# Storing normed rows with their columns dealt out, so that gathers and transposes read neighbouring columns

### What is the reference?

```python
h = rmsnorm(x, ln_ffn)
lg = h @ w_rg + b_rg                      # 4 groups
le = h @ w_re + b_re                      # 16 experts, 4 to a group
# top-1 group, then the top-2 experts in it: gate[..., e]
for e in range(16):
    y = (silu(h @ w_eg[e]) * (h @ w_eu[e])) @ w_ed[e]      # 1024 -> 512 -> 1024
    out = out + gate[..., e:e + 1] * y
```

### What does the change do?

The norm writes column q * 8 + k of a row to place k * 128 + q, so that a block of 128 neighbouring places holds every eighth column. The scattered and reloaded rows inherit that order. The router's weights are loaded in it, and the one-hot gather and the transposes of expert rows take neighbouring places. The transposes for the router and its products are written as before.

```diff
-                pool.dma_start(wr[:, :, 0:NG], flat("w_router_group").rearrange("(k p) n -> p k n", p=P)
+                pool.dma_start(wr[:, :, 0:NG], flat("w_router_group").rearrange("(p k) n -> p k n", p=P)
...
-                pool.dma_start(wr[:, :, NG:], flat("w_router_expert").rearrange("(k p) n -> p k n", p=P)
+                pool.dma_start(wr[:, :, NG:], flat("w_router_expert").rearrange("(p k) n -> p k n", p=P)
...
+            def dealt_rows(t):
+
+                dve.wait_ge(s_r, NT + t + 1)
+                dealt = lambda a: a.rearrange("p (q k) -> p k q", k=KD)
+                return ve.scalar_tensor_tensor(out=h2[:, t].rearrange("p (k q) -> p k q", k=KD), in0=dealt(x[:, t]),
+                                               scalar=rr[:, NT + t:NT + t + 1], in1=dealt(lnb[:, :]),
+                                               op0=ALU.mult, op1=ALU.mult)
...
-                norm_rows(NT + t, h2[:, t]).then_inc(s_hn, 1)
+                dealt_rows(t).then_inc(s_hn, 1)
...
-                    ins = pe.matmul(bank[4 + k // 4][:, (k % 4) * P:(k % 4 + 1) * P], h2[:, t, k::KD],
+                    ins = pe.matmul(bank[4 + k // 4][:, (k % 4) * P:(k % 4 + 1) * P], h2[:, t, k * P:(k + 1) * P],
                                     oh[:, t], start=t == 0 and k % 4 == 0, stop=t == NT - 1, skip_group_check=True)
...
-                        ins = pe.transpose(bank[4 + half][:, q * P:(q + 1) * P], xe[:, par, 4 * half + q::KD], ident[:, :])
+                        ins = pe.transpose(bank[4 + half][:, q * P:(q + 1) * P],
+                                           xe[:, par, (4 * half + q) * P:(4 * half + q + 1) * P], ident[:, :])
```

More of the change, by code:

```diff
@@ L2116, in _ @@
                     for k in range(KD):
-                        ins = pe.transpose(bank[4 + k // 4][:, (k % 4) * P:(k % 4 + 1) * P], xe[:, 0, k::KD],
+                        ins = pe.transpose(bank[4 + k // 4][:, (k % 4) * P:(k % 4 + 1) * P], xe[:, 0, k * P:(k + 1) * P],
                                            ident[:, :])
```

### Where does the old version spend its time?

How to read it: one execution, slowest core, us unless ns; L and a number is a source line. 1 busy time by engine, 2 the same in 40 slices (tenths; PEclk the granted TensorE clock), 3 DMA queues, 4 the chain that set the end, 5 groups by cost and what they waited for, 6 DMA issues and landing times.

```text
span 950.0 us, 14702 instructions
## 1 busy us (share of the span) xinstructions
PE 887.1 (93%) x5287; PEld 772.9 (81%) x5287; DVE 586.7 (62%) x757; ACT 446.7 (47%) x652; POOL 108.1 (11%) x169
## 2 busy tenths in 40 slices
PE   5999999899899999999999998999999999983898
PEld 3778888788799998999878896888888888872686
DVE  5567455865434353233434646989989989984752
ACT  5412444333233333222412426888888888872431
POOL 3445620000000000000001040000000000003400
PEclk9999999999999999999999998999999999996799
DMA  9024794120455664633200579999999999996311
GB/s 313 1 89 127 224 293 115 34 78 12 133 160 179 193 186 130 199 97 109 89 23 1 210 280 394 341 409 409 413 411 412 412 411 412 412 334 205 116 45 56
DMA packets 97074, 201.09 MB, mean 212 GB/s; under 512 B 6670, under 2 KB 44206, under 8 KB 97024
## 3 DMA queue, kind: packets, MB, share of 16 engines
q1 hardware_dynamic: 88384, 170.32, 49.7%
q0 software_dynamic: 8640, 30.09, 9.3%
HBM read 173.08 MB, written 27.30 MB: 211 GB/s over the span
## 4 chain that ended last, share of the span: by engine, by line
PE 89%; DVE 5%; issue 2%; ACT 2%; POOL 1%; DMA 1%; POOLq 0%; DVEq 0%; ACTq 0%
PE bank L451 25%; PE bank L453 25%; PE bank L452 25%; PE bank L1704 2%; PE bank L2033 2%; PE bank L1871 1%; PE bank L2050 1%; PE bank L1818 1%; PE bank L1913 1%; PE bank L1983 1%; PE bank L1887 1%; ACT whi L403 1%; DVE wlo L407 1%; PE bank L2073 1%; PE bank L1831 1%
## 5 line engine op out<-in xcount | busy, mean ns | idle before, releaser
L407 DVE TENSOR_TENSOR wlo<-raw,whi 128x1024 fp32r<-128x1024 f32 (+1 forms) x266 | 309.0, 1189 | 125.5 <-ACT whi L403 121.1
L403 ACT ACTIVATE whi<-raw 128x1024 fp32r<-128x1024 f32 (+1 forms) x266 | 269.6, 1033 | 151.6 <-PE bank L453 139.8
L451 PE MATMUL bank<-hh,whi 128*128 128x320 f32 x448 | 142.4, 318 | 0.0
L453 PE MATMUL bank<-hl,whi 128*128 128x320 f32 x448 | 138.7, 310 | 0.0
L452 PE MATMUL bank<-hh,wlo 128*128 128x320 f32 x448 | 138.7, 310 | 0.0
L451 PE MATMUL bank<-whi,hh 128*128 128x512 f32 x280 | 114.0, 407 | 8.1 <-DVE hl L1162 5.9
L453 PE MATMUL bank<-wlo,hh 128*128 128x512 f32 x280 | 111.1, 397 | 0.0
L452 PE MATMUL bank<-whi,hl 128*128 128x512 f32 x280 | 111.0, 396 | 0.0
L451 PE MATMUL bank<-whi,xh 128*128 128x512 f32 x256 | 102.4, 400 | 4.2 <-issue 4.2
L453 PE MATMUL bank<-wlo,xh 128*128 128x512 f32 x256 | 100.9, 394 | 0.0
L452 PE MATMUL bank<-whi,xl 128*128 128x512 f32 x256 | 100.8, 394 | 0.0
(11 more groups left out here) (251 smaller groups left out, 1315.6 us busy)
## 6 DMA issues: line engine op xcount, KB each, us to landing
raw<-in_w_exp_gate SPq DMA_DIRECT2D x64, 512.0 KB, 7.8
raw<-in_w_exp_up SPq DMA_DIRECT2D x64, 512.0 KB, 9.3
raw<-in_w_exp_down SPq DMA_DIRECT2D x64, 512.0 KB, 9.0
raw<-in_w_in SPq DMA_DIRECT2D x40, 512.0 KB, 6.2
moe_rows<-zero POOLq DMA_DIRECT2D x16, 512.0 KB, 13.1
kc<-in_cache_k SPq DMA_DIRECT2D x16, 512.0 KB, 5.3
vc<-in_cache_v SPq DMA_DIRECT2D x8, 1024.0 KB, 5.2
moe_out<-y POOLq DMA_DIRECT2D x16, 512.0 KB, 6.8
```

The costliest lines, as they stand in the source:

```text
L403: nc.scalar.activation(part(whi[:, u.slot], short), part(raws[u.raw], short), ACT.Copy).then_inc(s_hi, 1)
L407: nc.vector.tensor_tensor(out=part(wlo[:, u.slot], short), in0=part(raws[u.raw], short), in1=part(whi[:, u.slot], short).bitcast(F32), op= ...
L451: pe.matmul(out, a_hi, b_hi, start=first, stop=False, skip_group_check=True)
L453: return pe.matmul(out, a_hi, b_lo, start=False, stop=last, skip_group_check=True)
```

### How fast was the old version?

| | us |
|---|---|
| median of 3 runs (947.8 to 954.7) | 949.83 |
| the profiled execution's own time | 951.68 |
| its span | 950.0 |
| TensorE busy in the span | 887.1 (93%) |
| TensorE weight load busy | 772.9 |
| VectorE busy | 586.7 |
| ScalarE busy | 446.7 |
| GpSimd busy | 108.1 |

### What did the forecast say?

The prediction took TensorE to bound the kernel where the change acts. Its terms, 10.3 for the gather + 0.3 for later transposes - 2.5 for the fetch wait, sum to 8.1 us gained; forecast 941.5 us, range 937 to 947.

### Faster or slower?

Run time went down by 0.73%.

The changed kernel took 945.46 us (median of 20 runs, 941.53 to 948.08); the kernel before, measured beside it, took 952.6 us (20 runs; the 949.83 us given above was the median of its first three). The ratio is 0.9927, with a 95% interval of 0.9919 to 0.9936: 7.1 us, or 0.7%, faster. The profiled run of the changed kernel took 948.08 us, the slowest of its 20, so the two profiles differ by less (950.0 and 946.4 us of span).

What follows compares the result with a forecast made beforehand.

Steps and rivals of the forecast that it cites:

- The stride is what slows the gather: Expert 0's one-hot gather on TensorE: without the eight-element stride, 18.93 us falls to about 8.6, so 10.3 us leave the chain.
- The doubt, that loading and 128 moving columns simply add up: Strongest way to miss: in the gather, full fp32 loading and moving add up, not the stride; some 2 us gained, time 948.
- The later transposes are worth little although their loads are as strided: Transposes of later experts' rows: 0.89 us per eight while strided, so neighbouring columns give only 0.02 us x 15 = 0.3 us.
- The fetch of expert 1's rows binds instead, and costs 2.5 us: The fetch then waits for GpSimd's scatter, comes about 2 us sooner while TensorE comes 10 us sooner; loss 2.5 us.
- this slack: The 4.24 us stall after expert 1's transposes was said to hold some slack, because ScalarE was still splitting weights.
- The dealt norm is off the chain: The norm writing the new column order may cost VectorE more, but off the chain; no term in the sum.

### Why was the prediction right?

The main cause of the 7.1 us: the one-hot gather of expert 0's rows, which stood whole on TensorE's path, fell from 19.0 to 9.0 us, because its stationary operand is no longer read with a stride of eight elements (32 bytes). With that one operand strided again and all else of the change kept, the kernel took 952.99 us, no faster than before the change (952.6 us). About 3 us of the 10 were given back at once, in a wait for the next expert's rows and at the low clock behind it: with these rows fetched from elsewhere, without the wait, the first product of expert 1 came 2.9 us sooner.

The sum, term by term, from the traces, between the first transposes of h2 and the last ones of expert rows. The two traces differ ahead of and behind this stretch too, by 0.9 and 2.6 us the other way, so that its 7.15 us meet the measured 7.1 us in part by luck. TensorE reaches the transposes of expert 1's rows at 577.26 us before and at 573.76 - 4.62 = 569.14 us after the change.

| | predicted | measured |
|---|---|---|
| gather | 10.3 | 19.01 - 9.02 = 9.99 |
| norm longer, on the path | 0 | 41.43 - 42.22 = -0.79 |
| gather's end to the transposes of expert 1 | 0 | 13.86 - 14.01 = -0.15 |
| from there to expert 1's first product | -2.5 | 5.29 - 8.04 = -2.75 |
| first product of expert 1 to the last transposes | 0.3 | 245.45 - 244.60 = 0.85 |
| sum | 8.1 | 7.15 |

The row of -0.15 is one of counting: before, the transposes are counted from their start, 0.23 us after the start of the product ahead of them, and after the change from that product's end, 0.39 us after its start. Counted alike it is 0.01, and the row below it -2.91.

- *The stride is what slows the gather, and with neighbouring columns its 80 instructions take some 108 ns each.* Right. Their weight loads went from 335 to 192 ns, which is what the router's product with unstrided operands takes, and the instructions from 237 to 9.02 / 80 = 113 ns apart. The Trainium skill, SBUF — State Buffer, section "Door 1: The DMA port swizzle", says in a note that SBUF has lines of 16 bytes and that every access that crosses to a new line pays a penalty. The rows agree for TensorE's loads and for VectorE at 32 bytes; they agree at 16 bytes as well, where the loads of the transposed hidden rows (every fourth element) take 204 ns against 140 ns. The same note of the Trainium skill goes on that four fp32 are how far one can stride for free; read as a stride of four elements, these 204 ns speak against it.
- *The doubt, that loading and 128 moving columns simply add up.* It falls: with 128 moving columns and neighbouring weights the gather runs nearly at the pace of the router's products with 20 (113 and 107 ns).
- *The later transposes are worth little although their loads are as strided.* Right in kind. With those strided alone the kernel took 946.65 us, and a group of eight 0.89 for 0.87 us: most of their slow loads hides behind the product ahead. The term of 0.3 us was too small: by the traces they are worth 0.6 us.
- *The fetch of expert 1's rows binds instead, and costs 2.5 us.* Right in kind, and right in size (2.75 us) by luck, since two errors cancel. The first: the fetch was to come 2 us sooner and came 1.4 us later (65.88 for 64.45 us from the first transposes). The two weight loads that TensorE's earlier end lets go are queued into the scatter and lengthen it: with both cut to an eighth, the way from the scatter's first descriptor to the fetch was 17.8 and not 20.9 us. The second: the stall behind these transposes had more slack than the prediction took it to have. In the run with the cut loads the fetch came 1.6 us sooner than before the change (62.82 us), nearly as forecast, and nothing was lost: 5.14 us from where TensorE reaches the transposes to the first product of expert 1 (569.33 - 1.20 to 573.27), for 5.29 us before. The prediction saw this slack and gave ScalarE's splits as its cause. They ended at 578.83 us; it was VectorE's, up to 581.25 us, that stood ahead of the rows.
- A part of the 2.75 us was in no term: TensorE's clock. After the wait of 4.62 us the eight transposes ran at a granted clock of 0.50 (1.2 GHz, the lower level) and took 1.97 us, for 0.89 us at 1.00 before. By these rows about 1.1 us of the loss is the clock, and the rest the lateness of the rows, of which the shorter stall (1.46 for 4.24 us) absorbed part.
- In the kernel's time the loss is less sure. With the two loads cut it took 943.34 us and with the rows fetched early 942.85 us, 2.1 and 2.6 us less than the changed kernel, but by four executions each, whose intervals hold the time of the changed kernel. By the traces the first product of expert 1 came 3.0 and 2.9 us sooner.
- *The dealt norm is off the chain.* Wrong, by a small term. At 2.24 for 1.28 us a tile the last tile's norm held up the copy of h2T behind it on VectorE, and TensorE's last transposes for the router waited for that copy. With the norm alone put back the router ended 0.7 us sooner; in the kernel's time (945.64 us) that does not show.
- The forecast of 941.5 us was 4.0 us low. 2.8 us of that is the start: the kernel before took 952.6 us over 20 runs and not 949.83. The rest is the gain, 7.1 for 8.1 us: the norm's 0.8 us that was left out, 0.3 us in the gather and 0.4 us around the transposes of expert 1's rows, against 0.55 us more than forecast behind them; 0.2 us is rounding.

The 0.85 us after the first product has two parts. From one group of transposes to the next it is 17.77 us before the change and 17.73 us after it, 0.60 us over 13 such stretches; with these transposes alone strided it is 17.77 us, with the gather alone strided 17.73 us, so this part is theirs. The other 0.24 us lies ahead of the second group (14.56 and 14.32 us from the first product) and is of the size that TensorE's clock would make: after the stall the products run 0.43 us apart for 0.23, at a granted clock of 0.52 before the change (near the 1.2 GHz level of the two, 1.2 and 2.4), and the chain shows 13 such products before the change and 11 after it.

### What carries over to other kernels?

A strided stationary operand costs where weight loads follow each other without a long product to hide them: 80 in a row lost 10 us here, 120 in groups of eight behind 512-column products lost 0.6 us. Move the stride to an engine with slack, but count the last tile, which may have none. When the main engine is freed early, ask what its end releases: here two prefetches were let go into the middle of a scatter that the next fetch depends on, and without most of that megabyte in its way the next expert began 3.0 us sooner (the kernel's time, 943.34 for 945.46 us over four runs, is too close to tell). And a wait can cost twice: behind 4.62 us of waiting the first eight instructions took 1.97 us for 0.89 us at the lower clock.

### What did the runs show of the hardware that was not expected?

- VectorE's norm on 1024 fp32 elements with both inputs read at a stride of 32 bytes takes 2242 ns for 1285 ns, 1.74 times as long, about the factor of TensorE's weight loads in the gather (335 for 192 ns).
- One or both of GpSimd's last two scatter descriptor steps took 1.82 to 2.07 us instead of 0.95 us in each run in which the gather was short, also with the weight loads cut, and neither where it was long. VectorE's splits of weights overlap them, but earlier splits (from 550.63 us in the changed kernel) overlap descriptors of 0.97 and 1.09 us. What doubles them stays open.
- After a stall of similar length the number of products at the low clock differs: 13 products 0.43 us apart after 4.24 us of waiting before the change, 5 after 4.09 us with the rows fetched early. What sets it stays open.
